# More landing buffers for streamed weights, in memory that falls free around the last value block

## The diff under test

Buffers get a name by group, and each a first and last place. In `few`, one buffer more lies in the pooling gate's memory until place 95; eight lie in the normalized tokens' two halves, two of them free after each of the first four chunks of the last value block (places 94, 97, 101, 105); others lie in the pooling sums (place 90), in parts of the keys (98, 108, 123), values (95, 123), pages and scores (from 111), and queries (108, 127). Some end early, where `x_own`, `h` and other late tensors need the bytes. `many` gets nine early buffers and six late ones beside its five. The store of new values is cut in two halves, issued after each value block; the first load into the values' or pooling memory waits for the store or for the pooling steps.

```diff
-IN_X, IN_PAGES, IN_V, IN_KV = 3, 5, 4, 7
+IN_PAGES, IN_V = 5, 4
+X_FREE = [STREAM.index((KV, KV_BLOCKS - 1, j)) for j in range(4)]
...
         if s.HALVES:
-            raws = ([(-1, always)] * s.RAW + [(-1, K_END)] * IN_PAGES + [(KV_LAST[0], K_END)] * IN_V
-                    + [(KV_LAST[-1], always)] * (2 * s.PARTS + IN_X) + [(s.AT_FREE, always)] * (IN_PAGES + IN_KV))
+            spans = {
+                "base": base,
+                "early": [(-1, K_END)] * IN_PAGES + [(KV_LAST[0], K_END)] * IN_V + [(-1, s.GP_IN_FROM - 1)],
+                "parts": [(KV_LAST[-1], always)] * (2 * s.PARTS),
+                "x": [(X_FREE[j], (s.X_OWN_FROM if j < 2 else s.H_FROM) - 1) for j in range(4)] + [(n, always) for n in X_FREE],
+                "pages": [(pages_used[0], always)] * 2 + [(pages_used[1], always)] * 2 + [(turned(PROMPT, s.P_UNITS - 1), always)],
+                "pool": [(POOLED_AT, LAST[B_ATTN] - 1), (POOLED_AT, LAST[B_OUT] - 1), (POOLED_AT, always)],
+                "soft": [(turned(CACHE, GROUPS - 1), always)],
+                "kT": [(values_used[1], min(T_AFTER) - 1), (values_used[1], LAST[B_OUT] - 1)] + [(n, always) for n in keys_used],
+                "v": [(values_used[0], always)] * 2 + [(values_used[1], always)] * 2,
+                "vs": [(APPLY_NEW + 1, always)],
+                "q": [(scored(PROMPT, s.P_UNITS - 1), always), (LAST[B_POOL - 1], always)],
+            }
...
         else:
-            raws, pairs = [(-1, always)] * s.RAW, [(-1, always)] * s.PARTS
+            spans = {
+                "base": base,
+                "early": ([(-1, s.PSC_FROM - 1)] * 2 + [(-1, LAST[B_POOL] - 2)] * 2 + [(-1, KV_LAST[-1])] * 2
+                          + [(-1, LAST[B_OUT] - 1)] * 2 + [(-1, TURN_S - 1)]),
+                "late": [(LAST[B_POOL - 1], always)] * 3 + [(s.AT_FREE, always)] * 3,
+            }
...
                 def load(n):
                     before = s.HELD_BY[n]
-                    if s.HALVES and s.SLOT[n] >= s.SLOTS - IN_KV and s.TIMES[n] == 1:
-                        sp.wait_ge(stored, 16 * 3)
-                    if before >= 0 and s.HALVES:
+                    group, index, first = s.GROUP[s.SLOT[n]], s.INDEX[s.SLOT[n]], s.TIMES[n] == 1
+                    if first and group == "v":
+                        sp.wait_ge(v_stored[index // 2], 16)
+                    if first and group == "vs":
+                        sp.wait_ge(stored, 16 * 2)
+                    if first and group == "pool":
+                        sp.wait_ge(u_stored, 16 * 2)
+                        sp.wait_ge(*pooled)
+                    if before >= 0 and (s.HALVES or first):
                         sp.wait_ge(used, before + 1)
...
+                    if n - 1 in KV_LAST[2:]:
+                        store_values(KV_LAST.index(n - 1) - 2)
                     if n == KV_LAST[-1] + 1:
-                        store_values()
+                        store_sample_values()
```

More of the change, by code:

```diff
@@ L188, in ring @@
         always = PLACES
-        if s.HALVES:
-            raws = ([(-1, always)] * s.RAW + [(-1, K_END)] * IN_PAGES + [(KV_LAST[0], K_END)] * IN_V
-                    + [(KV_LAST[-1], always)] * (2 * s.PARTS + IN_X) + [(s.AT_FREE, always)] * (IN_PAGES + IN_KV))
+        scored = lambda kind, part: s.SCORE_AFTER[s.AT[kind, part]] + 1
+        turned = lambda kind, part: scored(kind, part) + TURN_W
+        keys_used = [scored(PROMPT, s.P_UNITS // 2 * 2 - 1 - n) for n in (2, 0)]
+        values_used = [n + 1 for n in s.APPLY_HALF]
@@ new lines, in ring @@
+        pages_used = [scored(CACHE, GROUPS - 1), s.APPLY_CACHE[-1] + 1]
+        s.GP_IN_FROM = LAST[B_GATE_POOL]
+        s.X_OWN_FROM, s.H_FROM, s.PSC_FROM = min(T_AFTER), LAST[B_OUT], KV_LAST[-1] if s.HALVES else KV_LAST[2] + 14
+        base = [(-1, always)] * s.RAW
+        if s.HALVES:
+            spans = {
[11 more added lines that the diff above has]
+            }
@@ L198, in ring @@
+            pairs = [(-1, always)] * s.PARTS
+        raws = [span for group in spans.values() for span in group]
+        s.GROUP = [name for name, group in spans.items() for _ in group]
+        s.INDEX = [k for group in spans.values() for k in range(len(group))]
         s.SLOTS = len(raws)
@@ L203, in ring @@
             slot = min((k for k in range(s.SLOTS) if n <= raws[k][1]), key=lambda k: (raw_read[k], k))
+            assert raw_read[slot] < n
             s.SLOT[n], s.HELD_BY[n] = slot, raw_read[slot]
@@ L217, in ring @@
         after = lambda place: min((n for n in range(PLACES) if s.HELD_BY[n] >= place), default=PLACES)
-        s.PSC_AT = after(KV_LAST[-1])
-        s.X_OWN_AT = after(s.AT_FREE) + 2
+        s.PSC_AT = after(s.PSC_FROM)
+        s.X_OWN_AT = after(s.X_OWN_FROM)
     def pieces_in(s, n, m):
@@ L322, in __init__ @@
         beside_keys, in_values = (landing(IN_PAGES), landing(IN_V)) if s.HALVES else ((), ())
+        pad = lambda name, size: (f"under_{name}", [P, size // 4], F32)
         pairs, after_kv = region(ring("w_hi", s.PARTS, F32R) + ring("w_lo", s.PARTS, F32R),
@@ L326, in __init__ @@
         if s.HALVES:
-            in_x = landing(IN_X)
             at_pages, in_pages, after_at = region(pages, beside_keys, landing(IN_PAGES))
@@ L338, in __init__ @@
         if s.HALVES:
-            (self.gp_in,), = region((("gp_in", gate, F32),))
-        (self.qs, self.qblk), = region((("qs", [P, PAIRS, 32], F32), ("qblk", [P, PAIRS, 2 * s.QW], F32)))
-        (self.xq,), = region((("xq", [P, KD, s.ROWS if s.HALVES else NT], F32),))
+            (self.gp_in,), in_gp = region((("gp_in", gate, F32),), landing(1))
+        (self.qs,), = region((("qs", [P, PAIRS, 32], F32),))
+        (self.qblk,), after_q = region((("qblk", [P, PAIRS, 2 * s.QW], F32),), landing(1) if s.HALVES else ())
+        (self.xq,), after_xq = region((("xq", [P, KD, s.ROWS if s.HALVES else NT], F32),), landing(1) if s.HALVES else ())
         (self.total, self.total_s, self.total_o), (
@@ L351, in __init__ @@
         if not s.HALVES:
-            (self.xb_hi, self.xb_lo), late = region(x_parts, (("hg", [P, 4, s.ROWS], F32),))
-            self.hg = late[0]
+            (self.xb_hi, self.xb_lo), (self.hg, *late_x) = region(x_parts, [("hg", [P, 4, s.ROWS], F32)] + landing(3))
         late = [(f"{name}{i}", [s.ROWS, COL], F32) for name in ("silu", "hid") for i in range(2)]
-        nats, u_turn, pool_x, self.sq, late = region(
+        nats, u_turn, pool_x, self.sq, late, in_u = region(
             [(f"nat{i}", [P, COL], F32) for i in range(s.NAT + 1)] + [("hsq0", [P, COL], F32), ("hsq1", [P, COL], F32)],
@@ L359, in __init__ @@
              ("soft", [P, COL], F32), ("z_s", [P, GP * PAGE], F32), ("sum_s", [P, GP * PAGE], F32), ("wT_s", [P, GP * PAGE], F32)),
-            () if s.HALVES else (both("pool_x", PT),), [(f"sq{i}", [P, KC, s.TOK], F32) for i in range(2)], late)
+            () if s.HALVES else (both("pool_x", PT),), [(f"sq{i}", [P, KC, s.TOK], F32) for i in range(2)], late,
+            landing(3) + [pad("soft", 13120 - 3 * 4096)] + landing(1) if s.HALVES else [pad("gated", 4 * COL * 4)] + landing(3))
         (self.u_nat, self.u_ext, self.win_a, self.win_b, self.soft, self.z_s, self.sum_s, self.wT_s) = u_turn
@@ L364, in __init__ @@
         under_kT = [("under_kT", [P, PAIRS, s.SEQ], F32)]
-        (self.kT, self.v, self.kTs, self.vs), (self.x_raw,), after, under_v, more_pair = region(
+        in_kT = landing(2) if s.HALVES else [pad("sample", 148192 - 148064)] + landing(3)
+        (self.kT, self.v, self.kTs, self.vs), (self.x_raw,), after, under_v, more_pair, in_kT = region(
             (("kT", [P, PAIRS, s.SEQ], F32), ("v", [P, 2, s.NB, COL], F32), ("kTs", [P, PAIRS, NT], F32),
@@ L368, in __init__ @@
             (("x_raw", [P, KD, s.TOK], F32),), [both("mix_x", KD), both("h_x", KD)] + (
-                landing(IN_KV) if s.HALVES else [both("o_x", PAIRS)]),
-            under_kT + list(in_values) if s.HALVES else (),
-            under_kT + [("w_hi_v", chunk, F32R), ("w_lo_v", chunk, F32R)] if s.HALVES else ())
+                landing(7) if s.HALVES else [both("o_x", PAIRS)]),
+            [pad("kT", 4 * PAIRS * s.SEQ)] + list(in_values) if s.HALVES else (),
+            [pad("kT_v", 4 * PAIRS * s.SEQ), ("w_hi_v", chunk, F32R), ("w_lo_v", chunk, F32R)] if s.HALVES else (),
+            in_kT if s.HALVES else [pad("mix", 8 * KD * s.ROWS)] + in_kT)
         if s.HALVES:
@@ L378, in __init__ @@
         merged = [("psc", [s.ROWS, D], F32), ("mp", [s.ROWS, D], F32), ("x_own", [s.ROWS, D], F32), ("h", [s.ROWS, D], F32)]
-        small = [("o_s", [P, 2 * P], F32)]
         if s.HALVES:
[L381 to L385, removed]
+            two_tiles = 4 * KC * s.TOK
+            padded = lambda name: [spec for i, here in enumerate(landing(4))
+                                   for spec in (here, pad(f"{name}{i}", two_tiles - 4 * KC * COL))]
+            rest = 4 * two_tiles - 2 * 4 * D
```

(39 more changed lines are left out.)

## The program it belongs to

```python
h = rms_norm(x, g) @ w_in                      # 2048 x 8192: q, k, v, u, g_attn, g_pool
q, k, v, u, g_attn, g_pool = jnp.split(h, cuts, axis=-1)
q, k = rms_norm(q, q_g), rms_norm(k, k_g)      # 16 heads x 64
o_attn = stick_breaking(q, k, v, sb_bias, ...) # prompt: causal over 512; sampled: 2048 paged keys as well
o_pool = pool_branch(u_ext, pos, w_pool, pool_scale)   # trailing means over 2, 4, 8, 16 rows
mixed = sigmoid(g_attn) * (o_attn @ w_attn_proj) + sigmoid(g_pool) * o_pool
h = x + mixed @ w_out
gate, up = jnp.split(rms_norm(h, norm2_g) @ w_gate_up, 2, axis=-1)     # 2048 x 11264
y = h + (silu(gate) * up) @ w_down                                     # 5632 x 2048
```

## The kernel as it stood

| | before |
|---|---|
| median of 3 runs | 904.11 us |
| lowest to highest | 904.07 to 924.59 us |
| profiled execution, its own time | 905.67 us |
| its span, slowest core (core 2) | 903.5 us |
| spans of cores 0 to 7 | 880.9, 882.0, 903.5, 899.5, 898.5, 895.5, 898.8, 894.4 us |
| moved by DMA, core 2 | 257.28 MB |
| PE / DVE / ACT / POOL busy | 703.3 / 214.8 / 198.1 / 71.8 us |
| chain that ended last | DMA 58%, PE 31%, DVE 5% |
| weight loads | 444 of 512 KB, 19.0 us from issue to landing |
| cache page gathers | 9.1 us (keys), 8.8 us (values) to landing |

### One profiled run, no edit

One profiled execution on the slowest core, in us unless ns is written; L12 is line 12 of the kernel. 1 busy time (PEld: TensorE's weight loads), 2 busy tenths in 40 slices (PEclk: granted clock), 3 DMA queues, 4 the chain that ended last, 5 costly groups with the idle time before them and its releaser, 6 DMA issues.

```text
span 903.5 us, 8354 instructions; the slowest of 8 cores (880.9 to 903.5 us)
## 1 busy us (share of the span) xinstructions
PE 703.3 (78%) x3327; PEld 277.4 (31%) x3327; DVE 214.8 (24%) x326; ACT 198.1 (22%) x328; POOL 71.8 (8%) x81
## 2 busy tenths in 40 slices
PE   3999999999996999877766666766666767766664
PEld 2566555556653555411111111111111111111110
DVE  4623521565625343142110000000000000000000
ACT  4514311555552342241111111010100110000000
POOL 3730000021221211000000000000000000000000
PEclk9999999999997999998999999999999999999998
DMA  8985975258686798799999999999999999999994
GB/s 229 321 270 179 297 256 206 100 144 294 225 276 203 224 316 266 220 319 324 334 315 338 320 335 319 338 321 331 334 328 327 330 325 336 316 338 312 337 319 165
DMA packets 71054, 257.28 MB, mean 285 GB/s; under 512 B 8233, under 2 KB 8361, under 8 KB 70880
## 3 DMA queue, kind: packets, MB, share of 16 engines
q1 hardware_dynamic: 66000, 239.19, 81.2%
q0 software_dynamic: 5008, 17.49, 6.0%
HBM read 255.52 MB, written 1.17 MB: 284 GB/s over the span
## 4 chain that ended last, share of the span: by engine, by line
DMA 58%; PE 31%; DVE 5%; issue 2%; ACT 2%; SPq 2%; DVEq 0%; ACTq 0%
DMA few_raw<-weights 56%; PE ps L577 19%; PE ps L636 8%; DMA few_x_raw<-xT 2%; PE ps L604 2%; DVE few_w_lo L1141 1%; PE ps L705 1%; SPq L547 1%; DVE few_hms L1236 1%; PE ps L778 1%; DVE few_nat L1248 1%; PE ps L719 1%; PE ps L735 1%; PE ps L751 0%; ACT few_w_hi L846 0%
## 5 line engine op out<-in xcount | busy, mean ns | idle before, releaser
L636 PE MATMUL ps<-few_raw,few_h_x 128*64 128x512 f32 x704 | 191.1, 623 | 89.8 <-DMA few_raw<-weights 88.8
L636 PE MATMUL ps<-few_raw,few_act_x 128*64 128x512 f32 x352 | 96.1, 627 | 42.5 <-DMA few_raw<-weights 42.2
L577 PE MATMUL ps<-few_w_hi,few_xb_hi 128*128 128x512 f32 (+1 forms) x262 | 108.9, 416 | 18.3 <-DVE few_w_lo L1141 18.3
L636 PEld LDWEIGHTS ps<-few_raw,few_h_x 128*64 128x64 f32 x704 | 35.1, 135 | 237.1 <-DMA few_raw<-weights 236.8
L577 PE MATMUL ps<-few_w_hi,few_xb_lo 128*128 128x512 f32 (+1 forms) x262 | 104.4, 399 | 0.0
L577 PE MATMUL ps<-few_w_lo,few_xb_hi 128*128 128x512 f32 (+1 forms) x262 | 104.3, 398 | 0.0
L636 PE MATMUL ps<-few_raw,few_xq 128*64 128x512 f32 x320 | 80.3, 621 | 4.3 <-DMA few_raw<-weights 4.3
L1141 DVE TENSOR_TENSOR few_w_lo<-few_raw,few_w_hi 128x1024 fp32r<-128x1024 f32 x41 | 52.5, 1279 | 83.2 <-ACT few_w_hi L846 83.1
L577 PEld LDWEIGHTS ps<-few_w_hi,few_xb_hi 128*128 128x128 f32 (+1 forms) x262 | 49.1, 187 | 47.2 <-DVE few_w_lo L1141 19.8
L846 ACT CAST few_w_hi<-few_raw 128x1024 fp32r<-128x1024 f32 x41 | 42.6, 1042 | 75.8 <-PE ps L604 43.3
L636 PEld LDWEIGHTS ps<-few_raw,few_act_x 128*64 128x64 f32 x352 | 17.9, 136 | 120.1 <-DMA few_raw<-weights 119.6
(11 more groups left out here) (175 smaller groups left out, 544.9 us busy)
## 6 DMA issues: line engine op xcount, KB each, us to landing
few_raw<-weights SPq DMA_DIRECT2D x444, 512.0 KB, 19.0
few_x_raw<-xT SPq DMA_DIRECT2D x8, 516.0 KB, 15.4
few_psc<-pool_scale SPq DMA_DIRECT2D x1, 512.0 KB, 8.4
few_x_own<-x_own SPq DMA_DIRECT2D x1, 512.0 KB, 21.9
y<-few_y SPq DMA_DIRECT2D x4, 128.0 KB, 12.1
few_const<-const SPq DMA_DIRECT2D x1, 462.5 KB, 11.5
few_kc<-cache_k,few_index_k POOLq DMA_INDIRECT x16, 9.1
few_vc<-cache_v,few_index_v POOLq DMA_INDIRECT x16, 8.8
```

The source lines that it names most:

```text
L577: mm = nc.tensor.matmul(out, x, w[:, k, :], start=start and i == 0, stop=stop and i == 2)
L636: mm = nc.tensor.matmul(bank(i)[k * s.ROWS:(k + 1) * s.ROWS, :], operand(i)[:, at, 0:s.ROWS], raw(n)[:, k, :], start=j == 0, stop=kt >= BL ...
```

## Expected

Weight DMA was taken to bound the second half, TensorE setting the pace until about 376 us. Of 27.6 us idle, 4.2 stay and 5 are lost: 18 us, taken as 19 given the chunk count; 885 us, range 872 to 898.

## Measured

Change in run time: -2.5%.

| | before | after |
|---|---|---|
| median | 904.09 us | 881.69 us (880.57 to 883.7) |
| ratio, 95% interval | | 0.9753 [0.9738, 0.9768] |
| span of core 0 | 880.9 us | 838.5 us |
| span of core 1 | 882.0 us | 860.7 us |
| spans of cores 2 to 7 | 894.4 to 903.5 us | 878.9 to 881.5 us |

What follows compares the result with a forecast made beforehand.

Steps and rivals of the forecast that it cites:

- Idle DMA ahead of the stretch bound by weights is paid at the end: Second half of the span: DMA is full from slice 18 on at 312 to 338 GB/s, so earlier idle time lengthens the run.
- 23.4 us of idle time after 277 us can be filled: From 260 to 380 us DMA idles 27.6 us; 4.2 before 277 us stay, hardly any of the rest need remain.
- Loads held back by the pooling wait cost 5 us of DMA: Loads 98 to 100 block SyncE from 254.2 to 276.9 us; DMA has 13 us of work against some 18 before.
- The count of chunks landed by 371 us gives 27 us or more: Second estimate of the gain: about 141 chunks landed at 371 us against 121 to 124, 27 us or above.
- The lead isn't lost, since TensorE has room later: Later in the run TensorE is busy about 14 of 20 us, so the lead in loaded chunks is kept.
- More waiting for page gathers could make it slower: Gathers stretch from 9 towards 19 us, eight groups each stall TensorE some 5 us, buffers fill: 915 us; slower 0.05.
- Core 0 doesn't set the end: Core 0, with a span of 880.9 us before the change, was taken not to set the kernel's end.

## Review

### Why the prediction came true, and which of its steps did not

The main cause: in cores 1 to 7 the weight DMA, which sets the end, had stood idle for part of the time while TensorE worked through places 97 to 119 (a place is a 512 KB chunk of weights in TensorE's order), since only six landing buffers were there. The change gives up to 25 of them by then. On core 2 DMA moved 8.2 MB more from 280 to 380 us, and the time fell by 22.4 us, 0.9753 [0.9738, 0.9768]. With the same buffers free only from place 119 on the ratio was 0.9994 [0.998, 1.0007]; with the buffer counts of the kernel before in cores 1 to 7 it was 1.0003 [0.9991, 1.0015].

- *Idle DMA ahead of the stretch bound by weights is paid at the end.* Right, and in size: 7.2 MB net at 328 GB/s are 22.0 us. The Trainium skill, "HBM Reference", Specifications, gives a core about 358 GB/s when both cores of a pair stream. The traces show for core 2 328 to 333 GB/s over 420 us with DMA share 1.00, and the sum goes by those.
- *23.4 us of idle time after 277 us can be filled.* Right: from 280 us on core 2's DMA share rose from between 0.54 and 0.88 to between 0.99 and 1.01. That 23.4 lies so near the measured 22.4 us is partly luck. By bytes the filled stretch gave 8.2 MB, 25.1 us, as the rate had also been lower than the share says; 0.9 MB, 2.9 us, were given back from 380 to 440 us, where DMA moved less at full share, and 0.1 MB was missing before. The lead (how many chunks may be loaded ahead of TensorE) was taken to grow to about 28 chunks; the buffers allow 25.
- *Loads held back by the pooling wait cost 5 us of DMA.* This step failed. It had SyncE stand 23 us in front of loads 98 to 100, from the end of place 90 at 254.2 us to that of pooling at 276.9 us. SyncE stood 8.8 us. The group of matmuls that ends at 254.2 us isn't place 90's: counted back from place 119, the last such group, it is place 86's, and place 90's is the next in the chain of the kernel before, done at 267.2 us:

```profile
261.47 5.76 PE ps L577 x24
```

In the mean of cores 2 to 7 nothing was lost against the kernel before from 260 to 280 us, 4.8 MB then and 4.9 MB now (core 2 alone moved 0.6 MB, 1.9 us, less). With the pooling buffers offered only from place 97 that wait was gone, and the kernel took 0.9795 [0.9774, 0.9817], 3.8 us more than with the wait instead of 5 us less, though on another chip; DMA moved 1.7 MB less from 260 to 300 us on core 2, 1.3 MB in the mean of cores 2 to 7. The step counted what the wait holds back, and not what the three buffers let go when it ends: four loads within 2.6 us. Without it the sum would have been 23 us; the forecast of 19 us was 3.4 us low, which is most of this term.

- *The count of chunks landed by 371 us gives 27 us or more.* Too high by 5 us or more; the bytes and shares of the trace were the better account.
- *The lead isn't lost, since TensorE has room later.* Right, and more strongly than said. On core 2 TensorE got new waits of 4.9 us in all for two value gathers, and VectorE one of 17.4 us for x_own behind the weight queue, for which TensorE stood too. With x_own issued by GpSimd that load landed in 9.3 us instead of 23.4, and the time did not move beyond the scatter (0.9765 beside 0.9753). The Trainium skill, "DMA: Bandwidth & Descriptors", Queues, rings and completion order, says that each DMA engine takes turns between the queues it has work for; the two landing times agree with that.
- *More waiting for page gathers could make it slower.* It did not. On core 2 the gathers grew from 9.1 and 8.8 to 10.5 and 9.9 us in the median, those issued from 280 us on from 8.1 and 8.8 to 11.4 and 9.9 us, not to the weights' 19 us; and TensorE stood 4.9 us for the value gathers and 0.3 us for the key gathers in all, not some 5 us at each of eight groups.
- *Core 0 doesn't set the end.* True of the kernel as changed (838.5 us), but only because core 0 got buffers too. With its five buffers left, core 0 took 878.8 and 884.4 us while the others needed 847.9 to 872.4 us, and the chip took 881.0 and 886.6 us, where on the same chip the changed kernel with x_own issued by GpSimd took 871.0 to 876.5 us. That step took a core's distance from the end for safety, without comparing it with where the end was forecast to move: 880.9 us was nearly the predicted 885.

### What to carry to other kernels

Where the end is set by a stream that a buffer ring throttles earlier on, sum the stream's idle time in the earlier stretch, and ask how much lead may be standing at the moment when the stream takes over. In the three kernels measured here the smaller of the two was about the gain: 8 buffers early, 13 us at 1.6 us a chunk, gave 10.9 us; all 19 early, more than the idle time, gave 22 us; and buffers that came after that moment gave nothing. To find which place a group of matmuls belongs to, count the groups in the engine's timeline and not in the chain, which leaves out work that is not on it: here the chain left out one group, and a wait of 8.8 us was forecast as 23 us. New waits on an engine that has slack behind the stream can be left alone as long as the ring doesn't fill. When the slowest cores are to gain 20 us, look at whether the next slowest kind of core is within those 20 us.

### What was not expected of the hardware

A load put behind a full queue of 512 KB weight loads took 21.9 and 23.4 us to land on core 2, though it was 512 KB itself; issued by GpSimd, beside the same full queue, it took 9.3 us. The page gathers, also issued by GpSimd, lost 1.1 us (values) and 3.3 us (keys) on core 2, in the median of those issued from 280 us on, to a weight queue that was full, where DMA had been 0.54 to 0.88 busy.
